# An expert-retrieval block: the sixth unit's choice and five gathered rows change their places in the order

## The chip, the cores and the metric

The kernel runs on one core of a Trainium2 chip, in float32. The metric is the device time of one execution in microseconds (us). The core has a matrix engine (PE, TensorE), a vector engine (DVE, VectorE), an activation engine (ACT, ScalarE), GpSimd (POOL), which here only issues gathers, and SyncE (SP), which issues the plain transfers. All transfers run on the same 16 DMA engines.

## The reference

A block of 512 tokens of 1024 values passes a mixer (a state-space half and a differential-attention half) and then an expert retrieval, which is where the change lies:

```python
def block(xb):                                   # 128 tokens
    q = (xb @ w_q).reshape(tb, PEER_HEADS, 2, PEER_HALF)
    sc = jnp.einsum('thjd,hjnd->thjn', q, sub_keys)      # 8 heads, 2 halves, 128 keys
    s_half, i_half = lax.top_k(sc, K)                    # K = 16
    cand = (s_half[:, :, 0, :, None] + s_half[:, :, 1, None, :]).reshape(tb, PEER_HEADS, K * K)
    cand_idx = (i_half[:, :, 0, :, None] * N_KEYS + i_half[:, :, 1, None, :]).reshape(tb, PEER_HEADS, K * K)
    top_s, top_pos = lax.top_k(cand, K)
    idx = jnp.take_along_axis(cand_idx, top_pos, axis=-1)
    g = jax.nn.softmax(top_s, axis=-1)
    h = jax.nn.gelu(jnp.einsum('td,thkd->thk', xb, u[idx]), approximate=False)
    return jnp.einsum('thk,thkd->td', (g * h), v[idx])   # u, v: 16384 experts x 1024
```

So each token picks 128 of 16384 experts, and needs 128 rows of `u` and 128 rows of `v`.

## The kernel before, in words

The first two blocks of 128 tokens gather their rows. A **row** in the kernel's sense is one gather: for one slot of the 128, each of the 128 tokens fetches its own 4 KB row of `u` or `v`, 512 KB in all. There are 2 x 128 slots and two tables, so 512 rows. DVE takes each in with one instruction: for `u` (step `ru`, line 1541) a dot product with the normed token, for `v` (step `rv`, line 1546) a weighted sum into X. The slots go in eight **units** of 32 slots (UNIT = 32, LATE = 5). For the first five units the rows of `u` and `v` alternate, those of `v` 44 rows behind; for the units from the sixth (number 5) on, 32 rows of `u` are followed by their 32 rows of `v`. `row_stream` writes this stream down; its first 320 rows belong to the first five units.

The last two blocks of tokens don't gather. PE multiplies all experts instead: 128 steps `gl` (line 897), each with one 512 KB tile of transposed `u`, and later 128 steps of `v_products` (line 922), each with one 512 KB tile of `v`. Between, the gates of the chosen experts are spread over a map of all experts. This is done in 64 groups of four tokens, one per step `gl` from number 64 on: step `oh` makes the one-hots (DVE lines 1445 and 1447, ACT lines 1172 and 1177), `og` multiplies them on PE (line 916), and `gm` and `gw` (DVE, lines 1562 and 1566) multiply the map into the result.

Which experts a unit takes is its **choice**: `pick(n)` gives three steps, two steps `r` (lines 1360 to 1386, the top 16 of two heads) and a step `y` (lines 1398 to 1427), which writes the indices to IDX. GpSimd issues the gathers in the order of the rows (line 1591). Before the first row of a unit it waits for that unit's indices (`idx_ready`), and before any row for its place in the memory to be free (`used`). There are five places in the tile UV, and up to eight more in BIG: some that early tiles leave free (until the step `gl` that overwrites them) and, from the time of the `v` products on, some that these have read. From the first one-hots to the last there are only the five in UV.

All engines follow one list, `work_order`: each takes from it the steps that concern it, in its order. `rows(m)` puts the next m rows of the stream there. The 64 groups of one-hots are put in by a loop, with nine rows for four groups. Behind the loop come the choice of unit 5 with the last rows of the first five units, and then the choices of units 6 and 7 among the other rows. SP's order is written out by hand: tiles of `u`, then of `v`, each when its buffer is free, and among the first tiles of `v` the scores that the choices of units 5 to 7 read (line 584, stored away earlier and loaded back; the first step `r` of unit 5 waits for them by `sc_back`). The last steps are line 1574 (`fin`), which adds the result of the products to X when all products and all rows are done, and the store of X.

Of the kernel before, what the change touches and what calls it, by code (L numbers as in the profile page):

```python
# [35 lines left out]
UNIT = 2 * TOPK  # L36
# [4 lines left out]
LATE = 5  # L41
# [53 lines left out]
def work_order():  # L95


    on = lambda names, b: [(n, b) for n in names.split()]
# [4 lines left out]
    def rows(m):  # L103
        out = []
        while place[0] < len(stream) and (m or stream[place[0]][0] not in ("ru", "rv")):
            item = stream[place[0]]
            m -= item[0] in ("ru", "rv")
            out.append(item)
            place[0] += 1
        return out  # L110

    place_of_row = lambda: sum(kind in ("ru", "rv") for kind, _ in stream[:place[0]])

    o = many("x", 0, 4) + on("dt", 0) + many("x", 4, 5) + on("dt", 1) + many("cv", 0, 4)
# [38 lines left out]
    def pick(n):  # L153
        b, q = n // 4, n % 4
        return many("r", b * PH + 2 * q, b * PH + 2 * q + 2) + on("y", n)
# [6 lines left out]
    first, second, keys = pick(1)  # L162
# [12 lines left out]
    work = []  # L175
# [6 lines left out]
        if n in (11, 15):  # L182
            work += on("e", n)
    first, second, keys = pick(4)
    work += [first] + on("sel", 0) + rows(4) + on("oh", 0) + [second] + rows(3) + on("oh", 1) + [keys]
    work += rows(1) + on("ws", 3)
    spent, w = 0.0, 0
    for j in range(FIRSTJ):
# [17 lines left out]
        o += on("gw", j - 1)  # L206
        o += rows(1 + (k % 4 == 0))
    o += on("gm", NGRP - 1) + on("gw", NKEY - 1)
    left = 2 * LATE * UNIT - place_of_row()
    first, second, keys = pick(LATE)  # L210
    o += rows(left // 2) + [first] + rows(left // 4) + [second] + rows(left // 8) + [keys]
    for n in range(LATE + 1, NUNIT):
        first, second, keys = pick(n)
        o += rows(16) + [first] + rows(16) + [second] + rows(16) + [keys] + rows(16)
# [4 lines left out]
def block_program(nc, x, x_t, w_in, w_dt, w_out, w_q, keys_t, u, u_t, v, rows, ffn_w, cols, consts, out, away, x_kept):  # L219
    ctx = ExitStack()  # L220
    with ctx:
# [165 lines left out]
        dve_seq, lam_step, lam_act = sem("dve_seq"), sem("lam_step"), sem("lam_act")  # L387

        ORDER = work_order()
        nth = lambda names: {s: i for i, s in enumerate(s for s in ORDER if s[0] in names)}  # L390
        JOB = {s: n for s, n in nth(("x", "dt", "acs", "z", "q", "k", "v", "qt")).items()}
# [1247 lines left out]
```

## Time and profile before

| | us |
|---|---|
| three runs, median (lowest to highest) | 1438.3 (1437.46 to 1440.38) |
| the profiled execution, its own time | 1438.13 |
| span of the profiled execution | 1436.2 |
| PE busy / DVE busy / ACT busy / POOL busy | 1379.3 / 1098.2 / 411.8 / 618.8 |

The span goes from the first to the last instruction; some 1.9 us lie around it. Times in the rows below count from the span's start. A matmul's end is modelled, and matmuls overlap, so PE counts as busy nearly everywhere; whether it runs at its pace is read from the number of matmuls in a stretch. The granted clock of TensorE was 0.99 of full speed over the span. A gather has no duration of its own on POOL beyond its issue; when it has landed is seen only where DVE waited for it.

### The profile page before, as it was taken

The page shows a single profiled execution, that of the slowest core. Times are in us where ns is not written, and L with a number is a line of the kernel's source. Part 1 is how long each engine was busy: PE and PEld are TensorE (multiplying, and loading weights), DVE is VectorE, ACT ScalarE, POOL GpSimd, SP SyncE. Part 2 cuts the span into 40 slices and gives each one's busy share as a digit, 9 for nine tenths or more (in the row PEclk, how much of TensorE's full clock was granted, in tenths as well). Part 3 has the DMA queues.
Part 4 walks back from the last instruction along what each step waited for, and adds up shares of the span by engine and source line. Part 5 has one row for each costly group of instructions (what it writes and reads, how often), then busy time and mean ns, then how long its engine had stood idle before and what let it go on. Part 6 is the DMA issues. An engine that isn't in the chain of part 4 may idle for free.

```text
span 1436.2 us, 16310 instructions
## 1 busy us (share of the span) xinstructions
PE 1379.3 (96%) x5402; PEld 936.5 (65%) x5402; DVE 1098.2 (76%) x2545; ACT 411.8 (29%) x1147; POOL 618.8 (43%) x516
## 2 busy tenths in 40 slices
PE   7999999998999999999999999999999999999996
PEld 5556648566478888888888889985444444444442
DVE  4535445798799999999888899997867767775666
ACT  2443522443331111112666676672000000000000
POOL 0000000641755532532355677665477655654541
PEclk9999999999999999999999999999999999999998
DMA  7233334983999998897799999999999999999997
GB/s 296 99 117 132 118 121 180 346 293 129 381 387 386 387 340 308 334 358 269 272 377 377 368 372 388 384 375 391 338 409 409 409 409 409 409 410 409 409 410 309
DMA packets 121331, 467.69 MB, mean 326 GB/s; under 512 B 13728, under 2 KB 14112, under 8 KB 114720
## 3 DMA queue, kind: packets, MB, share of 16 engines
q0 software_dynamic: 73728, 268.47, 48.7%
q1 hardware_dynamic: 47520, 198.19, 35.9%
q8 instruction: 43, 0.70, 0.2%
q14 instruction: 40, 0.33, 0.1%
HBM read 462.67 MB, written 3.93 MB: 325 GB/s over the span
## 4 chain that ended last, share of the span: by engine, by line
PE 41%; DMA 29%; DVE 18%; issue 5%; POOL 4%; ACT 3%; DVEq 0%; SPq 0%; ACTq 0%
PE BANKS L897 14%; DMA BIG<-u,IDX 8%; DMA BIG<-v,IDX 8%; PE BANKS L922 8%; PE BANKS L699 8%; PE BANKS L691 7%; DMA UV<-v,IDX 7%; DVE X L1546 5%; DMA UV<-u,IDX 4%; POOL UV L1591 4%; DVE UV L1541 2%; DVE BIG L1541 1%; PE BANKS L880 1%; DVE BIG L1280 1%; DVE NMX L1481 1%
## 5 line engine op out<-in xcount | busy, mean ns | idle before, releaser
L1591 POOL DMA_INDIRECT UV<-u,IDX x147 | 184.4, 1254 | 418.0 <-DVE IDX L1427 260.2
L1591 POOL DMA_INDIRECT UV<-v,IDX x165 | 201.4, 1220 | 154.5 <-DVE UV L1541 74.7
L1546 DVE SCALAR_TENSOR_TENSOR X<-UV,HG,X 128x1024 f32<-128x1024 f32 x165 | 211.7, 1283 | 39.1 <-DMA UV<-v,IDX 35.4
L897 PE MATMUL BANKS<-T 128*128 128x256 f32 x1024 | 229.2, 379 | 1.6 <-DMA T<-u_t 1.6
L922 PE MATMUL BANKS<-T,BIG 128*128 128x512 f32 x512 | 225.3, 593 | 1.4 <-DVE BIG L1562 1.1
L922 PE MATMUL BANKS<-Y,BIG 128*128 128x512 f32 x512 | 225.1, 592 | 0.0
L897 PE MATMUL BANKS<-T,Y 128*128 128x256 f32 x992 | 221.9, 379 | 0.0
L1541 DVE SCALAR_TENSOR_TENSOR UV<-UV,Y 128x1024 f32<-128x1024 f32 x147 | 178.9, 1224 | 52.8 <-DMA UV<-u,IDX 51.2
L897 PEld LDWEIGHTS BANKS<-T 128*128 128x128 f32 x1024 | 192.0, 190 | 26.6 <-DMA T<-u_t 2.0
L897 PEld LDWEIGHTS BANKS<-T,Y 128*128 128x128 f32 x992 | 186.0, 190 | 24.0
L922 PEld LDWEIGHTS BANKS<-T,BIG 128*128 128x128 f32 x512 | 97.0, 190 | 124.1 <-issue 120.7
L1591 POOL DMA_INDIRECT BIG<-u,IDX x109 | 128.3, 1177 | 113.9 <-DVE BIG L1541 35.6
L699 PE MATMUL BANKS<-BIG,T 128*128 128x512 f32 x384 | 171.8, 605 | 5.6 <-ACT BIG L969 3.0
L922 PEld LDWEIGHTS BANKS<-Y,BIG 128*128 128x128 f32 x512 | 97.3, 190 | 122.5 <-issue 122.5
L691 PE MATMUL BANKS<-T,BIG 128*128 128x256 f32 x736 | 165.5, 383 | 3.3 <-ACT BIG L1125 1.6
L1541 DVE SCALAR_TENSOR_TENSOR BIG<-BIG,Y 128x1024 f32<-128x1024 f32 x109 | 132.2, 1224 | 34.5 <-DMA BIG<-u,IDX 34.1
L691 PEld LDWEIGHTS BANKS<-T,BIG 128*128 128x128 f32 x736 | 138.9, 192 | 25.1 <-issue 5.2
L1591 POOL DMA_INDIRECT BIG<-v,IDX x91 | 104.5, 1149 | 103.1 <-DVE BIG L1541 42.3
L1546 DVE SCALAR_TENSOR_TENSOR X<-BIG,HG,X 128x1024 f32<-128x1024 f32 x91 | 116.9, 1285 | 34.0 <-DMA BIG<-v,IDX 30.0
L699 PEld LDWEIGHTS BANKS<-BIG,T 128*128 128x128 f32 x384 | 73.5, 194 | 93.0 <-issue 92.8
L1143 ACT ACTIVATE BIG<-BANKS 128x256 f32<-128x256 f32 (+20 forms) x128 | 42.2, 330 | 186.6 <-PE BANKS L897 152.6
L1177 ACT ACTIVATE X<-X,KT 128x128 f32<-128x128 f32 x224 | 92.6, 485 | 0.0
(278 smaller groups left out, 1219.0 us busy)
## 6 DMA issues: line engine op xcount, KB each, us to landing
T<-u_t SPq DMA_DIRECT2D x64, 512.0 KB
T<-v SPq DMA_DIRECT2D x64, 512.0 KB
Y<-v SPq DMA_DIRECT2D x64, 512.0 KB
Y<-u_t SPq DMA_DIRECT2D x62, 512.0 KB
BIG<-w_in SPq DMA_DIRECT2D x23, 1024.0 KB
BIG<-w_q SPq DMA_DIRECT2D x16, 1024.0 KB
BIG<-w_out SPq DMA_DIRECT2D x8, 1024.0 KB
UV<-v,IDX POOLq DMA_INDIRECT x165
```

The source lines that it names most:

```text
L691: last = nc.tensor.matmul(bank[:, 0:HT], wt, src[:, c, :], start=(c == 0), stop=(c == KC - 1))
L699: last = nc.tensor.matmul(bank[:, :], T8[:, b // 2, c, b % 2 * P:(b % 2 + 1) * P], wt, start=(c == 0), stop=(c == KC - 1))
L880: last = nc.tensor.matmul(bank[:, k * P:(k + 1) * P], Q2[:, q_at(half, hj), b * P:(b + 1) * P], KEYS[:, hj, :] if half or c < 2 else KEYS_ ...
L897: last = nc.tensor.matmul(PS[(i + 2) % 4][:, 0:HT], ub[:, c, :], T8[:, 1, c, :], start=(c == 0), stop=(c == KC - 1))
L922: last = nc.tensor.matmul(PS[4 + 2 * t + n][:, :], HBUF[:, j, t * P:(t + 1) * P], STREAM[j % NS][:, n * HALF:(n + 1) * HALF], start=(j == ...
L1143: last = nc.scalar.activation(HBUF[:, i, n:HT], bank[:, n:HT], ACT.Gelu)
L1177: last = nc.scalar.activation(ONEHOT[:, i % 2, 1, k, :], ONEHOT[:, i % 2, 1, k, :], ACT.Relu, bias=KT3[:, 2, t:t + 1], scale=KT3[:, 3, t:t ...
L1280: ins = stt(XC[:, cb, :], XBC[:, cb, k:k + HT], w(k), XC[:, cb, :], ALU.mult, ALU.add)
L1481: nc.vector.reduce_max(NMX[:, i % 2, :], maps[:, :, 0:P * (b + 1)], AXX, negate=True).then_inc(mx_ready, 1)
L1541: stt(row, row, 1.0, Y[:, n // 4, :], ALU.mult, ALU.mult, accum_out=acc).then_inc(used, 1)
L1546: stt(xb, row, HG[:, n % 2, i % UNIT:i % UNIT + 1], xb, ALU.mult, ALU.add).then_inc(used, 1)
L1591: pool.indirect_dma_start(row_place(s), None, u if kind == "ru" else v, bass.IndirectOffsetOnAxis(IDX[:, b, c:c + 1], 0)).then_inc(row_in[ ...
```

## The change

Two places in `work_order` change. Ahead of the first one-hots (`oh` 0) nine rows of the stream are put in, where there were four; so from there to the end of the loop every step stands behind five more rows. Behind the loop there were 17 rows of the first five units left, and the choice of unit 5 stood among them: eight rows, `r`, four rows, `r`, two rows, `y`, three rows. Now 12 are left, and the order is two rows, `r`, one row, `r`, `y`, and the other nine rows behind it. The choices of units 6 and 7 move with it: they stand six rows earlier in the stream.

```diff
     first, second, keys = pick(4)
-    work += [first] + on("sel", 0) + rows(4) + on("oh", 0) + [second] + rows(3) + on("oh", 1) + [keys]
+    work += [first] + on("sel", 0) + rows(9) + on("oh", 0) + [second] + rows(3) + on("oh", 1) + [keys]
     work += rows(1) + on("ws", 3)
...
     o += on("gm", NGRP - 1) + on("gw", NKEY - 1)
-    left = 2 * LATE * UNIT - place_of_row()
     first, second, keys = pick(LATE)
-    o += rows(left // 2) + [first] + rows(left // 4) + [second] + rows(left // 8) + [keys]
+    o += rows(2) + [first] + rows(1) + [second] + [keys]
     for n in range(LATE + 1, NUNIT):
         first, second, keys = pick(n)
         o += rows(16) + [first] + rows(16) + [second] + rows(16) + [keys] + rows(16)
```

One line is gone, so line numbers behind it are one smaller in the changed kernel. No instruction is added or removed; PE's and SP's orders stay as they are.

DVE at the first one-hots, before; lines 1541 and 1546 are rows of `u` and `v`, line 1447 is the one-hot of group 0, and from line 1360 on stands the next step `r`:

```order
L1546 SCALAR_TENSOR_TENSOR X<-UV,HG,X 128x1024
L1541 SCALAR_TENSOR_TENSOR UV,H<-UV,Y 128x1024
L1546 SCALAR_TENSOR_TENSOR X<-BIG,HG,X 128x1024
L1541 SCALAR_TENSOR_TENSOR UV,H<-UV,Y 128x1024
L1447 TENSOR_TENSOR X<-CONST,KT 128x512
L1360 MAX SMALL<-BIG 128x8 x2
```

The same place after:

```order
L1545 SCALAR_TENSOR_TENSOR X<-UV,HG,X 128x1024
L1540 SCALAR_TENSOR_TENSOR UV,H<-UV,Y 128x1024
L1545 SCALAR_TENSOR_TENSOR X<-BIG,HG,X 128x1024
L1540 SCALAR_TENSOR_TENSOR UV,H<-UV,Y 128x1024
L1545 SCALAR_TENSOR_TENSOR X<-BIG,HG,X 128x1024
L1540 SCALAR_TENSOR_TENSOR BIG,H<-BIG,Y 128x1024
L1545 SCALAR_TENSOR_TENSOR X<-BIG,HG,X 128x1024
L1540 SCALAR_TENSOR_TENSOR UV,H<-UV,Y 128x1024
L1545 SCALAR_TENSOR_TENSOR X<-UV,HG,X 128x1024
L1446 TENSOR_TENSOR X<-CONST,KT 128x512
L1359 MAX SMALL<-BIG 128x8 x2
```

Five more rows stand between, two of `u` and three of `v`. They are rows 155 to 159 of the stream.

DVE behind the last group of the loop, before; line 1562 is `gm` 63, line 1566 `gw` 127, and from line 1360 on stands the first step `r` of unit 5:

```order
L1562 TENSOR_TENSOR BIG<-BIG,BANKS 128x128x4
L1566 TENSOR_TENSOR BIG<-BIG,BANKS 128x252
L1546 SCALAR_TENSOR_TENSOR X<-UV,HG,X 128x1024 x8
L1360 MAX SMALL<-T 128x8 x2
L1363 MAX_INDEX KT<-SMALL,T 128x8 x2
```

The same place after:

```order
L1561 TENSOR_TENSOR BIG<-BIG,BANKS 128x128x4
L1565 TENSOR_TENSOR BIG<-BIG,BANKS 128x252
L1545 SCALAR_TENSOR_TENSOR X<-UV,HG,X 128x1024 x2
L1359 MAX SMALL<-T 128x8 x2
L1362 MAX_INDEX KT<-SMALL,T 128x8 x2
```

Two rows (308 and 309 of the stream) stand ahead of the choice, where eight did (303 to 310).

DVE at the end of that choice, before; line 1427 writes the indices of unit 5, and line 1541 is that unit's first rows of `u`:

```order
L1420 TENSOR_TENSOR KT<-KT 128x512
L1421 TENSOR_REDUCE KT<-KT 128x32
L1427 SCALAR_TENSOR_TENSOR IDX<-KT 128x32
L1546 SCALAR_TENSOR_TENSOR X<-BIG,HG,X 128x1024
L1546 SCALAR_TENSOR_TENSOR X<-UV,HG,X 128x1024 x2
L1541 SCALAR_TENSOR_TENSOR UV,H<-UV,Y 128x1024 x3
```

The same place after:

```order
L1419 TENSOR_TENSOR KT<-KT 128x512
L1420 TENSOR_REDUCE KT<-KT 128x32
L1426 SCALAR_TENSOR_TENSOR IDX<-KT 128x32
L1545 SCALAR_TENSOR_TENSOR X<-UV,HG,X 128x1024 x9
L1540 SCALAR_TENSOR_TENSOR UV,H<-UV,Y 128x1024 x2
```

Nine known rows stand behind the indices now, where three did; all nine lie in the five places of UV.

## Rows read from the trace of the kernel before

**Rows 1.** The page's head.

```profile
span 1436.2 us, 16310 instructions
```

**Rows 2.** Timeline of the end: start us, us, engine, line, op, out<-in, count [idle before <-releaser].

```profile
1415.59 7.03 PE L922 MATMUL BANKS<-Y,BIG 128*128 128x512 f32 x16
...
1425.73 4.06 DVE L1546 SCALAR_TENSOR_TENSOR X<-UV,HG,X 128x1024 f32<-128x1024 f32 x3
1429.92 2.48 DVE L1574 TENSOR_TENSOR X<-X,BANKS 128x512 f32<-128x512 f32 x4
```

**Rows 3.** Stretches: length, busy us (instructions) per engine, clock, DMA share, GB/s.

```profile
680.00:700.00 20.00, 20.00 (x98) 17.73 (x97) 19.31 (x64) 9.40 (x27) 1.87 (x2) 1.00 0.64 211
...
1020.00:1040.00 20.00, 20.00 (x48) 8.83 (x47) 15.99 (x40) 1.51 (x2) 7.90 (x6) 1.00 0.82 289
...
1200.00:1300.00 100.00, 100.00 (x234) 44.27 (x233) 74.78 (x130) 3.02 (x4) 59.90 (x49) 1.00 1.03 409
```

**Rows 4.** Timeline of DVE around the first one-hots.

```profile
679.78 0.69 DVE L1447 TENSOR_TENSOR X<-CONST,KT 128x512 f32<-128x512 f32 x1 [2.32 <-ACT KT L1162]
...
685.19 1.28 DVE L1546 SCALAR_TENSOR_TENSOR X<-BIG,HG,X 128x1024 f32<-128x1024 f32 x1
...
688.73 0.34 DVE L1445 TENSOR_SCALAR X<-CONST,KT 128x128 f32<-128x128 f32 x1
...
701.06 0.72 DVE L1447 TENSOR_TENSOR X<-CONST,KT 128x512 f32<-128x512 f32 x1
...
707.25 1.22 DVE L1541 SCALAR_TENSOR_TENSOR UV<-UV,Y 128x1024 f32<-128x1024 f32 x1 [2.27 <-DMA UV<-u,IDX]
```

**Rows 5.** Timeline of POOL, the issues of rows 159 and 163.

```profile
656.12 0.99 POOL L1591 DMA_INDIRECT UV<-v,IDX  x1 [0.30 <-issue]
...
696.98 0.94 POOL L1591 DMA_INDIRECT UV<-v,IDX  x1 [18.31 <-DVE UV L1541]
```

**Rows 6.** Timeline of PE, the one-hot product of group 2.

```profile
704.85 1.05 PE L916 MATMUL BANKS<-X 128*128 128x128 f32 x8
```

**Rows 7.** Groups of DVE, 700 to 987 us: count | busy, mean ns | idle before, releasers.

```profile
L1546 DVE SCALAR_TENSOR_TENSOR X<-UV,HG,X 128x1024 f32<-128x1024 f32 x85 | 108.9, 1281 | 11.2 <-DMA UV<-v,IDX 10.0 <-issue 0.6
L1541 DVE SCALAR_TENSOR_TENSOR UV<-UV,Y 128x1024 f32<-128x1024 f32 x57 | 69.6, 1222 | 15.0 <-DMA UV<-u,IDX 14.7
```

**Rows 8.** Timeline of DVE from `gm` 63 to unit 5's first row.

```profile
986.74 0.68 DVE L1562 TENSOR_TENSOR BIG<-BIG,BANKS 128x512 f32<-128x512 f32 x1
...
988.24 1.29 DVE L1546 SCALAR_TENSOR_TENSOR X<-UV,HG,X 128x1024 f32<-128x1024 f32 x1 [0.49 <-DMA UV<-v,IDX]
...
1004.56 1.28 DVE L1546 SCALAR_TENSOR_TENSOR X<-UV,HG,X 128x1024 f32<-128x1024 f32 x1 [1.57 <-DMA UV<-v,IDX]
1005.76 0.48 DVE L1360 MAX8 SMALL<-T 128x8 f32<-128x128 f32 x2
...
1010.56 4.06 DVE L1546 SCALAR_TENSOR_TENSOR X<-UV,HG,X 128x1024 f32<-128x1024 f32 x3
...
1024.33 0.18 DVE L1398 TENSOR_TENSOR G<-KT 128x32 f32<-128x32 f32 x1
...
1030.23 1.28 DVE L1546 SCALAR_TENSOR_TENSOR X<-BIG,HG,X 128x1024 f32<-128x1024 f32 x1
...
1036.26 1.23 DVE L1541 SCALAR_TENSOR_TENSOR UV<-UV,Y 128x1024 f32<-128x1024 f32 x1 [1.98 <-DMA UV<-u,IDX]
```

**Rows 9.** Timeline of POOL, the issues of rows 308, 319 and 320.

```profile
989.79 0.94 POOL L1591 DMA_INDIRECT UV<-v,IDX  x1 [1.76 <-DVE X L1546]
...
1016.99 0.94 POOL L1591 DMA_INDIRECT UV<-v,IDX  x1 [0.30 <-issue]
1030.58 1.74 POOL L1591 DMA_INDIRECT UV<-u,IDX  x1 [12.65 <-DVE IDX L1427]
```

**Rows 10.** Timeline of SP, the load of the scores.

```profile
980.77 0.37 SPq L584 DMA_DIRECT2D T<-away  x1
```

**Rows 11.** Issues by line: KB, median us to landing; the load behind the scores'.

```profile
X<-x_kept SPq DMA_DIRECT2D x1, 1024.0 KB, 10.7
```

## The prediction

> **What bounds the kernel now.** I read the end first, then went back to whatever released it. The timeline of the end shows two chains that run beside each other. PE's last products start at 1415.59 and take 7.03, so PE is through at 1422.6; DVE takes in its last three rows from 1425.73 on, and the last step `fin` starts at 1429.92 [rows 2]. So the gathered rows end the kernel, and PE stands 7.3 us behind them. From the start of `fin` to the span's end at 1436.2 [rows 1] it is 6.3 us.
>
> The stretches say what the rows wait for. From 1200 to 1300 the DMA engines are full (share 1.03, 409 GB/s), and PE does 234 matmul records, one in 0.427 us [rows 3]. A tile of the `v` products has eight records, so it takes 3.42 us, and a tile of 524 KB in 3.42 us is 153 GB/s. The rows get the other 256 GB/s, which is 2.05 us for a row of 524 KB, where DVE needs 1.3. Behind the loop the end is thus a matter of bytes: a row less to fetch there is 524 KB at 409 GB/s, 1.28 us. What can be won is DMA time that lies idle earlier. There are two such places: from 680 to 700 only 211 GB/s are moved, and from 1020 to 1040 only 289 [rows 3].
>
> Whatever the rows win, PE sets a floor. Its second half of the `v` products waits for `gm` 63, DVE's last step of the loop, at 986.74 [rows 8]; so a loop that ends later moves PE's 1422.6 by as much.
>
> **Five rows ahead of the first one-hots: the loop starts later.** Three rows take 3.54 us (685.19 to 688.73), 1.18 us each [rows 4]; five take 5.9. They are at hand: the last of them was issued at 656.12, 21 us before it would be used [rows 5]. DVE waited 2.32 us for ACT ahead of the first one-hot [rows 4], and the rows cover that. So everything behind stands 3.6 us later: the one-hot of group 2, at 701.06, goes to 704.7 and ends at 705.4, while PE wants it at 704.85 [rows 4, 6]. PE then waits half a microsecond, which costs nothing by itself, since DVE and not PE ends the loop.
>
> What of the 3.6 us is left at the loop's end is the open term. In the loop DVE waits for rows alone, 24.7 us in all, and almost not for PE or ACT [rows 7]. A row's place is that of the row five before it, so a wait for the round trip moves with the shift, and such waits keep all of it: 3.6 us. A wait for the DMA engines' throughput doesn't move, and could take all of it back: 0. Between them I go by the first wait of the loop. It is 2.27 us at 707.25 [rows 4], and it comes from GpSimd's late start: row 163 had its place only at 696.98, after 18.31 us without an issue, and the next rows followed in a bunch [rows 5]. In the changed kernel the rows of these slots are fetched in the stretch from 665 to 693, since rows 155 to 159 free their places early; about 1 us of that wait goes. I take 2.5 us, nearer to the upper end.
>
> **Five rows fewer behind the loop.** Each is worth 1.28 us there, together 6.4 us, as long as the DMA engines have room for them ahead: the stretch from 680 to 700 leaves 198 GB/s for 20 us, 4.0 MB, and five rows are 2.6 MB. Inside the loop nine rows still belong to four groups, so nothing is given back there.
>
> **The choice of unit 5.** A step `r` takes 4.8 us (1005.76 to 1010.56), `y` takes 5.9 (1024.33 to 1030.23) [rows 8]; they only change their places. What matters is the DMA time they cost. Before, GpSimd had no row to issue from 1016.99 to 1030.58, as it had no indices yet [rows 9], and the stretch from 1020 to 1040 lost 120 GB/s for 20 us, 2.4 MB or 5.9 us [rows 3]. After, the indices are early, but the places are not. Counted from the start of `gm` 63: row 308 is used at +1.5 as row 303 was (988.24), and rows land 2.33 us apart (seven from 988.24 to 1004.56) [rows 8]. So row 309 is done at +5.1, the first `r` at +9.9, row 310 at +11.1, the second `r` at +15.9 and `y` at +21.8. In that time five places and one row used hold rows 310 to 315, and the last of them lands near +18. Row 316 needs the place of row 311, free at +23.0. The gathers lie idle from about +18 to +24, much as they did before between row 319's landing and row 320's issue. So I count this part at nothing: the hole moves some 15 us forward and keeps its 5.9 us. Its bounds are 2 us either way.
>
> One wait is new in kind. The first `r` of unit 5 needs the scores, whose load is issued at 980.77 [rows 10], and it would come at about 992 plus the shift instead of 1005.76. A larger load close behind took 10.7 us [rows 11], which puts the scores at 991.5 at the latest, with PE's own small shift on top. From below that is no wait; from above, as the trace shows only that they were there at 1005.76, it is 13.9 us. I take none, by the nearest row; a wait of w would lengthen the hole by 0.63 w (256 of 409 GB/s).
>
> **The sum.** Rows: 1429.9 + 2.5 - 6.4 + 0 = 1426.0. PE: 1422.6 + 2.5 = 1425.1, just below. `fin` at 1426.0 plus 6.3 makes a span of 1432.3. The profiled execution took 1438.13 for a span of 1436.2, 1.9 more, so 1434.2; the median of the runs, 1438.3, lies 0.2 above it: **1434.4 us**, 0.27% less. At most 0.9 us more is to be had from the rows, since PE follows directly.
>
> **A rule weighed.** Row 320 was issued at 1030.58 into nearly idle gathers, and DVE had it at 1036.26, 5.7 us later [rows 8, 9]. The Trainium skill, DMA: Bandwidth & Descriptors, section on the anatomy of one DMA by the GpSimd path, gives a fixed 2.0 us and the bytes over 436 GB/s: by that page a row would take an estimated 3.2 us. By the skill's figure the five places would empty sooner during the choice, which speaks against three steps with a single row between them: the hole would grow, and the sum would end near 1436. The trace doesn't bear it out, as the stream of `v` runs beside the gathers; what rows give for such a case is the third rival.
>
> **The rivals.**
> 1. *The shift stays.* All waits in the loop are round trips, and the 3.6 us arrive whole, or grow to some 6 as PE, held up half a microsecond at group 2, holds back other steps. For it speaks that DVE waits for nothing but rows; against it, that the DMA share there is close to full, so throughput must be part of it. 1435.5 to 1437.9. Chance 0.20.
> 2. *The shift goes.* The loop is throughput, DVE is back in step by its end (0 to 1 us). Rows 1423.5, PE 1422.6: 1431.9 to 1432.9. Chance 0.18.
> 3. *The hole grows.* If the rows in flight land at the full 409 GB/s, 1.28 us apart, rows 311 to 314 are in by +11.3; row 315, issued at about +11.5, is in by +17.2 (5.7 us as above). Then the gathers rest in two pieces, and the hole is some 8 us instead of 5.9; a late load of the scores comes to the same. 1436.5. Chance 0.12.
> 4. *Slower.* The loop's waits grow. They are 24.7 us on 142 rows, 0.17 us each; every row stands between two DVE steps, and one that lands late holds up one-hots, then PE, then the tiles of `u`. With the whole 3.6 us the kernel is 2.8 us faster still; it turns slower by more than a measurement tells when the waits grow by a further 5.7, to 30.4 us. 1441.2 and up. Against it: the loop's bytes and steps are the same. Chance 0.08.
>
> **How the numbers follow.** The forecast has 0.42, with a range of its own from 1433.4 (shift 1.5) to 1435.5 (3.6). A measurement here can tell about 0.2%, 2.9 us; so below 1435.4 is faster. That is nearly all of the forecast (0.38), all of the second rival (0.18), and a little of the first and third (0.04): 0.60. Slower takes the fourth and a trace of the others, 0.09, and 0.31 is left for no difference. The range that holds 8 in 10 leaves out the fourth rival and the far ends of the first and second: 1431.6 to 1438.0.
>
> **What would show it.** In the changed kernel's profile the first one-hot on DVE should start near 683.4 without a wait, and the one-hot of group 2 near 704.7; more GB/s should stand between 680 and 700, some 60 to 100. `gm` 63 near 989.2 (986.74 + 2.5) gives the shift. The hole should stand between about 1005 and 1015 and be as deep as before; none should be left between 1020 and 1040. PE's last product should end near 1425, and `fin` should start near 1426 with the two chains close together. If `gm` 63 stands beyond 993, or the first `r` of unit 5 waits for the scores by several us, the prediction fails at that term; if `fin` starts right behind PE well before the last row would have been due, the rows won more than PE lets through.

## The result, and the profile after

| | median, us (lowest to highest) | runs |
|---|---|---|
| before | 1437.88 (1435.11 to 1440.38) | 4 |
| changed | 1426.14 (1424.41 to 1429.86) | 4 |

The ratio is 0.994, 95% interval 0.9916 to 0.9964. The forecast was 1434.4 us with a range from 1431.6 to 1438.0. The direction was right; the time is 8.3 us below the forecast and below the whole range. The trace is of the slowest of the four runs (1429.86).

The page's head and the timeline of the end, changed kernel, beside [rows 1, 2]:

```profile
span 1427.1 us, 16312 instructions
```

```profile
1412.84 7.03 PE L921 MATMUL BANKS<-Y,BIG 128*128 128x512 f32 x16
...
1415.16 5.45 DVE L1545 SCALAR_TENSOR_TENSOR X<-BIG,HG,X 128x1024 f32<-128x1024 f32 x4 [1.20 <-DMA BIG<-v,IDX]
...
1420.74 2.48 DVE L1573 TENSOR_TENSOR X<-X,BANKS 128x512 f32<-128x512 f32 x4
```

PE is through at 1419.87, and the rows end 0.9 us behind it. Before it was 7.3 us. The two chains now end together, as forecast, but both some 5 us earlier than forecast (1425.1 and 1426.0).

Stretches of the changed kernel (length, busy us and instructions per engine, clock, DMA share, GB/s), beside [rows 3]:

```profile
680.00:700.00 20.00, 20.00 (x100) 17.70 (x99) 18.22 (x63) 9.31 (x24) 4.29 (x4) 1.00 0.76 281
...
1000.00:1020.00 20.00, 20.00 (x48) 8.91 (x47) 15.18 (x31) 1.51 (x2) 8.96 (x7) 1.00 0.80 284
1020.00:1040.00 20.00, 20.00 (x48) 8.85 (x47) 12.74 (x26) 0.00 (x0) 10.42 (x11) 1.00 1.03 411
```

The first stretch gained 70 GB/s from the rows fetched there. The hole of the choice stands one stretch earlier and is as deep as it was (284, before 289).

DVE around the first one-hots, beside [rows 4], and then its groups from 700 to 984 us (idle time and releasers at the end), beside [rows 7]:

```profile
682.36 0.71 DVE L1446 TENSOR_TENSOR X<-CONST,KT 128x512 f32<-128x512 f32 x1 [1.13 <-ACT KT L1161]
...
703.81 0.68 DVE L1446 TENSOR_TENSOR X<-CONST,KT 128x512 f32<-128x512 f32 x1
```

```profile
L1545 DVE SCALAR_TENSOR_TENSOR X<-UV,HG,X 128x1024 f32<-128x1024 f32 x88 | 112.6, 1280 | 12.0 <-DMA UV<-v,IDX 11.2
L1540 DVE SCALAR_TENSOR_TENSOR UV<-UV,Y 128x1024 f32<-128x1024 f32 x55 | 67.1, 1220 | 8.4 <-DMA UV<-u,IDX 7.7 <-issue 0.4
```

The one-hot of group 2 stands 2.75 us later than before. Even with five more rows ahead of it, the first one-hot still waits 1.13 us for ACT. In the loop DVE waits 18.9 us for rows, where it waited 24.7.

From `gm` 63 through the choice, DVE of the changed kernel, beside [rows 8]:

```profile
983.58 0.68 DVE L1561 TENSOR_TENSOR BIG<-BIG,BANKS 128x512 f32<-128x512 f32 x1
...
988.68 1.28 DVE L1545 SCALAR_TENSOR_TENSOR X<-UV,HG,X 128x1024 f32<-128x1024 f32 x1 [2.89 <-DMA UV<-v,IDX]
989.88 0.48 DVE L1359 MAX8 SMALL<-T 128x8 f32<-128x128 f32 x2
...
1006.47 0.19 DVE L1426 SCALAR_TENSOR_TENSOR IDX<-KT 128x32 int32<-128x32 f32 x1
1006.58 6.83 DVE L1545 SCALAR_TENSOR_TENSOR X<-UV,HG,X 128x1024 f32<-128x1024 f32 x5
```

The loop started later and yet ended 3.16 us earlier (983.58, before 986.74). In this trace the first `r` follows directly on its row, without a wait for the scores, and five rows have landed by the time `y` is done. GpSimd's wait is still there: the timeline of POOL has

```profile
996.23 0.93 POOL L1590 DMA_INDIRECT UV<-v,IDX  x1 [5.07 <-DVE X L1545]
1008.12 1.92 POOL L1590 DMA_INDIRECT UV<-v,IDX  x1 [10.96 <-DVE X L1545]
```

where before 12.65 us stood ahead of row 320 [rows 9]. It now waits for a place instead of for indices.

### The profile page after: what moved, and what is told of

It is laid out like the page before. It is cut to its first block, busy times and chain, and to the rows that moved or that the text cites. A ratio compares the mean times of both kernels' runs of the same rounds, so it can differ in the third digit from the quotient of the medians.

```text
span 1427.1 us, 16312 instructions
## 1 busy us (share of the span) xinstructions
PE 1375.3 (96%) x5402; PEld 936.2 (66%) x5402; DVE 1097.5 (77%) x2545; ACT 411.9 (29%) x1147; POOL 617.9 (43%) x516
## 4 chain that ended last, share of the span: by engine, by line
PE 36%; DMA 31%; DVE 18%; issue 6%; POOL 6%; ACT 2%; another core or an unknown queue 1%; SPq 0%; DVEq 0%; ACTq 0%
PE BANKS L896 14%; DMA BIG<-v,IDX 10%; PE BANKS L698 9%; PE BANKS L690 8%; DMA UV<-v,IDX 8%; DMA BIG<-u,IDX 7%; DMA UV<-u,IDX 6%; POOL UV L1590 5%; DVE X L1545 4%; DVE UV L1540 2%; DVE BIG L1540 1%; POOL BIG L1590 1%; PE BANKS L879 1%; DVE X L1446 1%
## 5 line engine op out<-in xcount | busy, mean ns | idle before, releaser
L1545 DVE SCALAR_TENSOR_TENSOR X<-UV,HG,X 128x1024 f32<-128x1024 f32 x157 | 201.2, 1282 | 39.3 <-DMA UV<-v,IDX 36.5
L1540 DVE SCALAR_TENSOR_TENSOR UV<-UV,Y 128x1024 f32<-128x1024 f32 x153 | 186.3, 1223 | 50.5 <-DMA UV<-u,IDX 47.3
L1590 POOL DMA_INDIRECT BIG<-u,IDX x103 | 119.8, 1163 | 123.0 <-DVE BIG L1540 40.7
L1590 POOL DMA_INDIRECT BIG<-v,IDX x99 | 115.6, 1168 | 102.5 <-DVE BIG L1540 48.4
L1545 DVE SCALAR_TENSOR_TENSOR X<-BIG,HG,X 128x1024 f32<-128x1024 f32 x99 | 127.2, 1284 | 39.3 <-DMA BIG<-v,IDX 35.3
L1540 DVE SCALAR_TENSOR_TENSOR BIG<-BIG,Y 128x1024 f32<-128x1024 f32 x103 | 125.0, 1224 | 26.2 <-DMA BIG<-u,IDX 21.8
```

The lines of the kernel that those rows point to most:

```text
L1540: stt(row, row, 1.0, Y[:, n // 4, :], ALU.mult, ALU.mult, accum_out=acc).then_inc(used, 1)
L1545: stt(xb, row, HG[:, n % 2, i % UNIT:i % UNIT + 1], xb, ALU.mult, ALU.add).then_inc(used, 1)
L1590: pool.indirect_dma_start(row_place(s), None, u if kind == "ru" else v, bass.IndirectOffsetOnAxis(IDX[:, b, c:c + 1], 0)).then_inc(row_in[ ...
```

## The experiments

The theory to test: the difference comes from the five rows at the end alone, the choice is worth nothing, and the loop's earlier end belongs to the traces and not to the change. The rivals: the choice's new place gains, the wait for ACT ahead of the first one-hot gives the rows a place for nothing (their cover), or the loop itself gets shorter. "Mean difference" is the mean of a kernel's runs less the mean of the runs of the kernel before on the same chip, with its standard error.

**1. One part alone.** The rows alone:

```diff
-    ... + on("sel", 0) + rows(4) + on("oh", 0) + ...
+    ... + on("sel", 0) + rows(9) + on("oh", 0) + ...
```

> Nine rows ahead of the first one-hots as in the change, the choice of unit 5 placed by the old rule (12 rows left: six, r, three, r, one, y, two). Theory A (rows ahead shorten the loop, and five rows fewer stand behind it; the choice's place is worth nothing): gm 63 some 3 us earlier than before, the rows end 437 us behind it as in the change, time within 2 us of the change's 1426. Rival B (the choice's place gives a good part): 3 to 7 us slower than the change, 1429 to 1433.

The choice alone:

```diff
-    left = 2 * LATE * UNIT - place_of_row()
-    o += rows(left // 2) + [first] + rows(left // 4) + [second] + rows(left // 8) + [keys]
+    o += rows(2) + [first] + rows(1) + [second] + [keys]
```

> The choice of unit 5 as in the change, four rows ahead of the first one-hots as before. Theory A: the loop is as before (gm 63 near 987), the idle hole of the gathers moves forward but stays as large, time 1438 within 2 us. Rival B: the hole shrinks and the rows end earlier, 1432 to 1435.

Beside both, first, the kernel before with five idle sums ahead of the first one-hot:

```diff
             def onehots(g):
+                if g == 0:
+                    for q in range(5):
+                        nc.vector.reduce_sum(SMALL[:, q:q + 1], Y[:, 0, :], AXX)
```

> The kernel before with five sums of 1024 values (some 5.7 us of DVE, no rows, results unused) ahead of the first one-hot, so that DVE starts the loop some 3 us later without a row more. Theory A1 (the loop takes a late start back by itself): gm 63 within 1 us of before, 1438. Theory A2 (a late start stays, and only the rows in hand shorten the loop): gm 63 3 to 4 us later, 1441 to 1442.

Second, nine rows ahead of the first one-hots as in the change, but the five rows taken out of the loop instead of from behind it. 17 rows stand behind the loop again, with the choice among them by the rule of the kernel before. Of this edit the line in the loop:

```diff
-        o += rows(1 + (k % 4 == 0))
+        o += rows(0 if k < 4 else 1 + (k % 4 == 0))
```

> Nine rows ahead of the first one-hots, but five fewer in the first four groups of the loop, so that the number of rows behind the loop and the choice of unit 5 are as before. If the rows ahead shorten the loop (theory A): gm 63 3 us or more earlier than before, the rows end 443 us behind it as before, 1432 to 1435. If only the five rows fewer behind the loop count (rival): gm 63 as before, 1438.

| 12 runs each, 35 of before | median, us | ratio (95%) | mean difference, us |
|---|---|---|---|
| before | 1431.68 | | |
| rows alone | 1428.68 | 0.9988 (0.9974 to 1.0002) | -2.8 ± 0.9 |
| choice alone | 1431.75 | 1.0003 (0.9985 to 1.002) | -0.4 ± 1.0 |
| five idle sums | 1431.54 | 1.0004 (0.9988 to 1.0021) | 0.1 ± 1.1 |
| rows from the loop | 1430.72 | 0.999 (0.9975 to 1.0004) | -1.4 ± 0.6 |

The kernel before is at 1431.7 here, not at 1438. The choice alone moves the hole and wins nothing: stretches of that kernel,

```profile
1000.00:1020.00 20.00, 20.00 (x48) 8.85 (x47) 14.57 (x23) 1.17 (x1) 9.62 (x8) 1.00 0.78 287
1020.00:1040.00 20.00, 20.00 (x48) 8.91 (x47) 11.69 (x17) 0.00 (x0) 9.91 (x10) 1.00 1.03 410
```

and its rows still end 7.2 us behind PE. With the rows alone PE ends the kernel, as in the changed one: the timeline of its end has

```profile
1412.38 7.03 PE L922 MATMUL BANKS<-Y,BIG 128*128 128x512 f32 x16
...
1419.44 2.48 DVE L1574 TENSOR_TENSOR X<-X,BANKS 128x512 f32<-128x512 f32 x4 [1.07 <-PE BANKS L922]
```

The fourth kernel keeps 17 rows behind the loop and has its rows 5.8 us behind PE. In its trace `fin` starts 442.2 us behind `gm` 63, with the rows alone 436.1. So the traces show the rows' win behind the loop; the timed difference between these two kernels, 1.4 ± 0.9 us, is not clear of noise. Five sums cost DVE 5.7 us and the kernel nothing that can be told.

**2. The difference again, and the floor of PE.** The changed kernel as it is; with five further rows ahead; and both kernels with the first 16 rows of `v` of the last unit neither fetched nor added, so that PE alone ends them.

> The change once more, beside many runs of before on one chip, as the runs of before spread from 1426 to 1438. Theory S (the rows' gain behind the loop is 6 to 7 us in every run, the loop's end is 2.5 to 3.6 us later, and the 11.7 us first seen are mostly a chance of the four runs of before): ratio 0.997 to 0.998, 3 to 4 us less. Theory L (the loop gets 3 us shorter): 9 us less, ratio 0.993 to 0.994.

```diff
-    ... + rows(9) + on("oh", 0) + ...
+    ... + rows(14) + on("oh", 0) + ...
```

> The change with 14 rows ahead of the first one-hots instead of nine, so ten more than before; seven are left behind the loop, six of them behind the choice. Theory S: DVE is 9.5 us later at the first one-hot, PE waits there, and as the rows' chain is already level with PE the five further rows win nothing: 3 to 6 us slower than the change. Theory L (rows ahead shorten the loop): as fast as the change or faster.

```diff
-        s += [("rv", n * UNIT + k) for k in range(UNIT)]
+        s += [("rv", n * UNIT + k) for k in range(16 * (n == NUNIT - 1), UNIT)]
...
-                            dve.wait_ge(used, ROWSEQ[("rv", i - 1)] + 1)
+                            dve.wait_ge(used, ROWSEQ[("rv", max(p for k, p in ROWSEQ if k == "rv" and p < i))] + 1)
```

> The change with the first 16 rows of v of the last unit left out (not fetched, not added), so that the rows end some 20 us before PE and PE alone sets the end. Theory: PE is the floor of the change, so this is only 0 to 2 us faster than the change. Rival (the rows still set the end): 8 us faster or more.

> The kernel before with the same 16 rows left out. Theory: PE stands 7 us behind the rows in it, so this is 7 us faster than before, and no more. The difference to the change with 16 rows left out is the shift of the loop's end alone: theory S 2.5 to 3.6 us in favour of before, theory L 3 us in favour of the change.

| 12 runs each, 35 of before | median, us | ratio (95%) | mean difference, us |
|---|---|---|---|
| before | 1430.12 | | |
| changed | 1428.38 | 0.998 (0.9962 to 0.9999) | -3.4 ± 1.0 |
| five further rows | 1432.14 | 1.0003 (0.9986 to 1.002) | 1.0 ± 0.9 |
| changed, 16 rows out | 1429.03 | 0.9983 (0.9966 to 1.0) | -2.7 ± 0.9 |
| before, 16 rows out | 1423.84 | 0.9957 (0.9935 to 0.9979) | -6.4 ± 1.1 |

Taking 16 rows from the changed kernel wins nothing that can be told (0.7 ± 1.1 us slower): PE's floor is reached. In the second trace of the changed kernel itself `fin` already waits for PE:

```profile
1420.20 2.48 DVE L1573 TENSOR_TENSOR X<-X,BANKS 128x512 f32<-128x512 f32 x4 [1.51 <-PE BANKS L921]
```

Taking them from the kernel before wins 6.4 us, which is about the stretch by which its rows ended behind PE (7.3 us in the first trace). Between the two kernels without these rows stand 3.7 ± 1.2 us: as PE ends both, that is what the loop's later end costs here. Five further rows cost 4.4 ± 1.0 us over the changed kernel. In that kernel's trace ACT is done at 680.04 and the first one-hot starts at 686.72, so nothing covers their DVE time any more.

**3. More traces, and twice the idle sums.** Two more traces of the kernel before, one of the changed kernel, and ten sums instead of five (`range(10)`).

> The kernel before, once more, for a second trace of it. Theory one: the profiled execution that the forecast started from was a long one of a kernel whose executions spread over 1426 to 1439 us, and its loop of one-hots was long by chance (290.6 us from the first one-hot product to gm 63; the kernels of the first round of experiments that leave its loop as it was had 285). Then this trace has a loop of 284 to 287 us and gm 63 near 982, and a span of 1427 to 1432, with the rows again 6 to 8 us behind PE. Rival: the loop of the kernel before is always near 290 and the change shortens it; then 289 to 292 again and gm 63 near 987.

> A third trace of the kernel before, with the same expectations as the second: by theory one the loop takes anything from 283 to 291 us and differs from the second trace by a few us; by the rival it is 289 to 292 in all.

> A third trace of the changed kernel. Its loop took 284.8 and 286.3 us in the first two. By theory one it lies in the same scatter as that of the kernel before, 283 to 291; by the rival it stays at 284 to 287 while that of the kernel before is 289 to 292. By both, PE ends gm 63 + 435 to 437.5 and the last step starts within 1.5 us of PE's end.

> The kernel before with ten sums over 1024 values ahead of the first one-hot on DVE, whose results nobody uses: twice the idle work of the earlier experiment, 11 us of DVE time, as much as ten rows further ahead cost DVE, but without their bytes. If a late DVE is what moves the loop's end, this costs what the ten further rows cost between one kernel and the next (3 to 7 us): 1434 to 1438 beside 1431 for the kernel before. If the shift comes with the rows' bytes and not with DVE's start, the loop takes the lateness back and the time stays within 1.5 us of the kernel before, as with five sums.

The executions of the traces took 1433.04 and 1436.48 us (before) and 1425.38 (changed); 17 runs of before on this chip have a median of 1435.18. In the second trace of the kernel before, the timeline of DVE has the first one-hots and `gm` 63 at

```profile
683.54 0.69 DVE L1447 TENSOR_TENSOR X<-CONST,KT 128x512 f32<-128x512 f32 x1 [7.45 <-ACT KT L1162]
...
704.81 0.72 DVE L1447 TENSOR_TENSOR X<-CONST,KT 128x512 f32<-128x512 f32 x1
...
983.02 0.68 DVE L1562 TENSOR_TENSOR BIG<-BIG,BANKS 128x512 f32<-128x512 f32 x1
```

its groups of DVE from 700 to 984 us are

```profile
L1546 DVE SCALAR_TENSOR_TENSOR X<-UV,HG,X 128x1024 f32<-128x1024 f32 x86 | 110.1, 1280 | 9.6 <-DMA UV<-v,IDX 8.9
L1541 DVE SCALAR_TENSOR_TENSOR UV<-UV,Y 128x1024 f32<-128x1024 f32 x59 | 72.2, 1223 | 9.6 <-DMA UV<-u,IDX 8.9 <-issue 0.5
```

and the timeline of the third trace has

```profile
683.26 0.69 DVE L1447 TENSOR_TENSOR X<-CONST,KT 128x512 f32<-128x512 f32 x1 [7.53 <-ACT KT L1162]
...
704.54 0.72 DVE L1447 TENSOR_TENSOR X<-CONST,KT 128x512 f32<-128x512 f32 x1
...
983.84 0.68 DVE L1562 TENSOR_TENSOR BIG<-BIG,BANKS 128x512 f32<-128x512 f32 x1
```

Two readings of the first trace don't hold here. The wait for ACT ahead of the first one-hot was 2.32 us there and is 7.45 and 7.53 in these. And the loop, from the one-hot of group 2 to `gm` 63, took 285.7 us there (701.06 to 986.74), and 278.2 and 279.3 here. In the three traces of the changed kernel so far it is 279.8, 280.5 and 277.9. Its earlier end is thus not the change's doing.

Ten sums have a median of 1438.85 us, ratio 1.0031 (1.0012 to 1.0051), 4.3 ± 1.2 us over before. The last step of ACT that the first one-hot waits for, and DVE, in that kernel:

```profile
677.72 0.27 ACT L1162 ACTIVATE KT<-BANKS 128x128 f32<-128x128 f32 x1
```

```profile
675.52 11.34 DVE L1439 TENSOR_REDUCE SMALL<-Y 128x1 f32<-128x1024 f32 x10
686.79 0.67 DVE L1450 TENSOR_TENSOR X<-CONST,KT 128x512 f32<-128x512 f32 x1
...
708.05 0.71 DVE L1450 TENSOR_TENSOR X<-CONST,KT 128x512 f32<-128x512 f32 x1
```

Here the cover is used up: ACT is done at 677.99, and the first one-hot starts 8.8 us behind it. The one-hot of group 2 stands 3.2 and 3.5 us later than in the two traces above, and 7.0 later than in the first. The loop doesn't take that back (279.2 us). So five sums, which the wait for ACT mostly covers, cost nothing that can be told, and ten cost 4.3 ± 1.2 us. Whether what is left over arrives whole isn't shown: in this execution more of the sums stood uncovered than the runs paid for.

**4. What the five rows cost at the loop's end.** The changed kernel against before once more, and three kernels that PE alone ends, each without the same 16 rows of `v`: before with five idle sums, before, and changed.

> The changed kernel against the kernel before once more, on whatever chip it comes to. Theory one: the difference is that of the long series so far, 3 to 4 us (1.0 cannot be excluded from single sessions), and the 11.7 us of the first four runs of each were the luck of eight runs with a spread of 3 us: 2 to 6 us here. Rival: the kernel before is really longer in some sessions, whenever ACT is ready late for the first one-hot, and the change takes all of that away: 8 to 12 us in some sessions, and then the kernel before stands at 1435 to 1438 here and the change at 1426.

> The kernel before with the first 16 rows of v of the last unit neither fetched nor added, and with five sums over 1024 values ahead of the first one-hot on DVE whose results nobody uses (5.7 us of DVE). As PE alone ends this kernel, the time shows the loop's end without the rows' part. Theory one, DVE's time: the wait for ACT ahead of the first one-hot covers 2.3 to 7.5 us of it, about 5 in the mean, and what is left over, 0.5 to 1.5 us, arrives at the end: 0.5 to 1.5 us over the kernel with the 16 rows left out and nothing else. Rival, the whole 3.7 us measured between the two kernels with 16 rows left out are DVE's lateness: then 3 to 5 us over it, as with the five rows.

> The kernel before with the first 16 rows of v of the last unit neither fetched nor added: the base for the two beside it. 6 to 7 us less than the kernel before, as the first time, since PE ends it and the rows ended the kernel before 7 us behind PE.

> The changed kernel with the same 16 rows left out. If what the five rows delay at the loop's end is their DVE time beyond the wait for ACT, this stands 0.5 to 1.5 us over the kernel before with 16 rows left out, like the one with the idle sums; if it is 3 to 4 us over it again while the one with the sums is not, the delay comes with the rows themselves, their transfers ahead of the loop; if both are 3 to 4 us over it, DVE's time does it and the wait for ACT covers little.

| 9 or 10 runs each, 24 of before | median, us | ratio (95%) | mean difference, us |
|---|---|---|---|
| before | 1435.42 | | |
| changed | 1431.49 | 0.9964 (0.9951 to 0.9978) | -4.9 ± 0.8 |
| before, 16 rows out, five sums | 1429.72 | 0.9964 (0.995 to 0.9978) | -5.5 ± 1.0 |
| before, 16 rows out | 1430.78 | 0.9958 (0.9939 to 0.9976) | -6.0 ± 1.1 |
| changed, 16 rows out | 1431.81 | 0.997 (0.9953 to 0.9986) | -4.5 ± 1.1 |

Over the kernel with 16 rows left out, the sums cost 0.4 ± 1.2 us and the five rows 1.5 ± 1.3. With the 3.7 ± 1.2 of the second experiment the price of the rows at the loop's end is 2.6 ± 0.9 us, and with the 0.1 ± 1.1 of the first that of the sums is 0.2 ± 0.8. The rows seem to cost more than their DVE time alone, but the two are not cleanly apart. The traces don't settle it, since the loop scatters more than that: `gm` 63 of the second-last and the last kernel of this table,

```profile
985.38 0.68 DVE L1562 TENSOR_TENSOR BIG<-BIG,BANKS 128x512 f32<-128x512 f32 x1
```

```profile
990.41 0.68 DVE L1561 TENSOR_TENSOR BIG<-BIG,BANKS 128x512 f32<-128x512 f32 x1
```

belong to loops of 284.0 and 287.5 us, while the kernel before with the same rows left out had 277.8 in the second experiment.

## Why the prediction was wrong

**Five rows fewer behind the loop: right.** Counted from `gm` 63, the last step `fin` starts 443.2 us later in the kernel before and 437.2 in the changed one, 6.0 less where 6.4 were forecast; 441.8 and 444.2 in the two further traces of before, 437.4, 437.4 and 438.1 in those of the changed kernel.

**The floor of PE: right.** PE's last product ends 435.3 to 438.0 us behind `gm` 63 in all eighteen traces (435.9 in the first). The changed kernel has 0.9, 0, 0.5 and 0 us between the two chains, so it stands on that floor, and 16 rows less win it nothing.

**The choice of unit 5: right.** The hole moved one stretch forward with the same depth, and the choice alone has a ratio of 1.0003. The steps stand where they were put: `y` ends 23.1 us behind `gm` 63, where 21.8 were forecast. The wait for the scores was taken as none, and that holds in three of the four traces of the changed kernel. In the fourth the first `r` did wait for them:

```profile
991.12 0.49 DVE L1359 MAX8 SMALL<-T 128x8 f32<-128x128 f32 x2 [1.62 <-DMA T<-away]
```

It cost that execution nothing, since its rows were still done before PE (`fin` waited 0.87 us for PE). The third rival is out with it: the hole did not grow (284, 286, 289 and 278 GB/s in its 20 us in the four traces of the changed kernel; 289, 288 and 287 in the three of before).

**The loop starts later: half right.** The forecast of 2.5 us left at the loop's end is met by the timed kernels (2.6 ± 0.9). But its working is not, so that the two agree is luck: "DVE waited 2.32 us for ACT ahead of the first one-hot" was the smallest of the six such waits seen in kernels without the rows (2.32, 7.45, 7.53, 3.18, 4.56, 5.09), and "so everything behind stands 3.6 us later" holds for that execution alone. In the changed kernel the first one-hot has between 1.13 us of wait left and 0.9 us of lateness (ACT done at 680.03, the one-hot at 680.88 in the second trace). The one-hot of group 2 starts at 702.3 in the mean of the six traces with neither the rows nor the sums, and at 703.0 in the four of the changed kernel and the three of kernels with the same nine rows ahead and the same loop: 0.7 us later, not 3.6. What the price comes from beyond that stays open: transfers ahead of the loop are a candidate, and no run here took them apart from the rows. The measured price doesn't rule out the rivals' nearest values either: the first rival's 3.6 lies 1.1 standard errors above it, the second's 1 lies 1.8 below.

**The sum: the step that failed.** "The profiled execution took 1438.13 for a span of 1436.2 ... the median of the runs, 1438.3, lies 0.2 above it" took one execution, and three runs close to it, for the kernel. That execution had a short wait ahead of the first one-hot, and a loop with 24.7 us of waits, 285.7 us long; in the next two traces of the same kernel the waits are 17.8 and 18.4 and the loop 6.4 to 7.5 us shorter. The timed runs of the kernel before spread from 1425.94 to 1443.18, and their mean is 1432.1, 1431.3, 1435.3 and 1435.7 in the four experiments; less the forecast 3.9 these make 1427.4 to 1431.8, where the changed kernel's means in the second and fourth are 1427.9 and 1430.9. The forecast `gm` 63 at 989.2 was built on that loop. It was measured at 983.58, 5.6 us earlier, which is all of the span's miss of 5.2 (1427.1, forecast 1432.3); in the three further traces of the changed kernel it stands at 982.79, 979.62 and 983.55. A further 3.7 us lie between the traced execution's time and the median of its four runs.

**The difference was right, its base was not.** Forecast were 3.9 us less than the profiled execution. The two long comparisons give 3.4 ± 1.0 and 4.9 ± 0.8, weighted 4.3 ± 0.6. The first four runs of each kernel gave 11.7. With a spread of about 3 us for one run the standard error of that is about 2, so luck alone is not a likely cause for the other 7. The kernel before is longer at some times, on one chip too: its mean was 1432.1 us on a chip in the first experiment and 1435.3 on the same chip in the third. The changed kernel moved with it where both were timed together: from the second experiment to the fourth, on two chips, the kernel before went from 1431.3 to 1435.7 and the changed one from 1427.9 to 1430.9. For the first four runs of each neither the chip nor the order is on record, so whether the two were timed under the same conditions can't be told, and the other 7 us stay open. The range was made of rivals within one execution. It had no term for the spread of the execution itself (a standard deviation of about 3 us), and with one it would have begun several us lower.

**Slower, the fourth rival**, needed the loop's waits to grow past 30.4 us; they were 18.9 in the first trace of the changed kernel.

## What to carry to other kernels

A wait that is used as cover should be read in more than one trace: it is the difference of two engines' arrivals, and here it ran from 2.3 to 7.5 us between executions of the same program. Work put ahead of a wait for another engine cost nothing that could be told while the wait covered most of it (five sums), and cost time beyond it (ten sums); work taken from behind the last bound stage wins only down to the next chain, so the two ends should be read side by side first. Where single runs of a kernel have a standard deviation of 0.2%, as here, a change of 0.2% to 0.4% is forecast as a difference, and the base gets a spread of its own in the range.

## What the runs showed of the hardware

The spread between executions of one kernel was larger than three runs let expect: 35 runs of the kernel before on one chip have a standard deviation of 2.7 us, 35 on another 3.1, and 17 of the third experiment 3.2. The time goes with the granted clock of TensorE, averaged over the span: of these 17 the two at 0.987 have a mean of 1441.7 us, the five at 0.99 1436.2, the four at 0.993 1432.2. Whether the lower clock makes the time, or PE's longer waits make the lower clock, no run here shows. In the other three experiments the runs with the lower clock are the longer ones too, less clearly.

One place where executions part is PE's wait for a tile of `u` ahead of the one-hots, at 609 to 611 us: 1.56 us in the first trace of before, 3.51 and 3.17 in the next two, 3.59 in the changed kernel's first. In the stretch from 580 to 640 the mean granted clock was 1.00 in the first of these, and 0.97, 0.94 and 0.94 in the others. In the changed kernel PE stood idle for these 3.59 us up to 609.35; from 609 to 614 its clock was 0.50 (the level of 1.2 GHz), with 4 matmul records in 1 us once it ran, and from 615 on it was 1.00 (2.4 GHz), with 6 to 7. The first one-hot, which waits for ACT in these four, starts at 679.78 behind the short wait, and at 683.54, 683.26 and 682.36 behind the long ones. Over all eighteen traces the two go together only loosely: the wait runs from 1.48 to 3.59 us and ACT's end from 677.99 to 683.50, with a correlation of 0.69, but a wait of 3.00 goes with 680.03 and one of 2.05 with 682.07. That the one makes the other was not tested.
